# Four transformer blocks on one core: input norms as row scales, transposes of the residual itself, post-norms by row half, and an up-projection of two matmuls

## The edit

The input norm no longer makes normalized rows. X itself is transposed, each half of its columns as soon as its residual is written, partly inside the GEMM before. The row scale is applied behind the GEMMs: folded into the token-major reads, the rotary tables, the MoBA queries and keys, the epsilon of the per-head norms, or, for an MLP, as the scale's square behind the down-projection. The keys' and queries' shared norm takes one set of transposes in place of two. The post-norms are finished for 128 tokens at a time, the last unit of their GEMM running row half by row half. The up-projection runs `whi` against both activation halves in one 512-column matmul and `wlo` against the high half in a 256-column one; the two column halves of the bank are added afterwards (ScalarE copies the one, VectorE adds the other), and ReLU and square become one VectorE operation in place of ScalarE's ReLU and GpSimd's square.

```diff
 (ScalarE)
-            def norm(name):
-                for q in range(4):
-                    act.wait_ge(residual, RESIDUALS[name] - 3 + q)
-                    act.activation(JUNK[:, m], X[...], ACT.Square, accum_out=norm_ss[...]).then_inc(ss_done, 1)
-                act.wait_ge(ms_done, n + 1)
-                act.activation(norm_sd, norm_ms, ACT.Sqrt, scale=1.0 / D, bias=eps_col).then_inc(sd_done, 1)
-                act.wait_ge(rstd_done, n + 1)
-                    act.activation(XN[:, 1, s], X[:, 1, s], ACT.Copy, scale=norm_rstd[:, 1:2])
+            def square(name, q):
+                act.wait_ge(residual, RESIDUALS[name])
+                act.activation(JUNK[:, m], X[:, m, f * UN:(f + 1) * UN], ACT.Square,
+                               accum_out=norm_ss[:, m, f:f + 1]).then_inc(ss_done, 1)
+            def root(name):
+                act.activation(norm_sd, norm_v, ACT.Sqrt).then_inc(sd_done, 1)
             def mlp(i, after):
-                def rectified(t):
-                        act.wait_ge(h_lo, t0 + t - 3)
-                    act.activation(HID[:, t % 4], psum[up_bank(t)][:, 0:T], ACT.Relu).then_inc(relu_done, 1)
+                def low_half(t):
+                        act.wait_ge(up_sum, t0 + t - 3)
+                    act.activation(UPL[:, t % 4], psum[up_bank(t)][:, T:2 * T], ACT.Copy).then_inc(up_low, 1)
...
                     hi_upto(ua + 4)
-                    rectified(4 * j + 3)
+                    low_half(4 * j + 3)
+                    if 1 <= j <= 4:
+                        square(name, j - 1)
                     hidden_hi(4 * j)
...
+                if after:
+                    hi_upto(b + MLP_UNITS + 1)
+                    turn_hi(after, (0, 1))
+                    hi_upto(b + MLP_UNITS + 2)
             def post_norm(i, u_of, bank0):
+                        if n == 0 or m: act.wait_ge(unit_used, u_of(n))
+                        else: act.wait_ge(half_done, i + 1)
...
-                act.wait_ge(pms_done, i + 1)
-                act.activation(post_sd, post_ms, ACT.Sqrt, scale=1.0 / D, bias=eps_col).then_inc(psd_done, 1)
+                        if n:
+                            act.wait_ge(pms_done, 2 * i + m + 1)
+                            act.activation(post_sd[:, m:m + 1], post_ms[:, m:m + 1], ACT.Sqrt, scale=1.0 / D,
+                                           bias=norm_w[:, m:m + 1] if i % 2 else eps_col).then_inc(psd_done, 1)
 (VectorE)
             def mlp(i, after):
+                def hidden(t):
+                    dve.wait_ge(up_low, t0 + t + 1)
+                    dve.tensor_tensor(UPZ[:, t % 2], psum[up_bank(t)][:, 0:T], UPL[:, t % 4], ALU.add)\
+                        .then_inc(up_sum, 1)
+                    dve.wait_ge(up_sum, t0 + t + 1)
+                    dve.scalar_tensor_tensor(HID[:, t % 4], UPZ[:, t % 2], 0.0, UPZ[:, t % 2], ALU.max, ALU.mult)\
+                        .then_inc(square_done, 1)
                 for j in range(MLP_STEPS):
                     lo_upto(ua + 3)
+                    hidden(4 * j)
+                    hidden(4 * j + 1)
+                    hidden(4 * j + 2)
                     lo_upto(ua + 4)
+                    hidden(4 * j + 3)
                     for f in range(UK):
                         hidden_lo(4 * j + f)
                     if j:
                         lo_upto(ua + 6)
+                    if j == 5:
+                        stats(name)
...
+                    for n in range(2):
+                        if n:
+                            lo_upto(b + MLP_UNITS + 1)
+                            turn_lo(after, (0, 1))
                         dve.wait_ge(unit_used, b + MLP_UNITS - 1 + n)
                         for m in range(MT):
-                            dve.tensor_tensor(x, x, psum[2 + 2 * n + m][:, :], ALU.add).then_inc(residual, 1)
+                            dve.scalar_tensor_tensor(x, psum[2 + 2 * n + m][:, :], norm_w[:, m:m + 1], x,
+                                                     ALU.mult, ALU.add).then_inc(residual, 1)
 (TensorE)
-            def norm_turn(name):
-                for f in range(2):
-                    pe.wait_ge(xn_ready, ...); pe.wait_ge(xn_act, ...)
-                    turn(name, XN, (2 * f, 2 * f + 1))
+            def feed(name, f):
+                pe.wait_ge(residual, RESIDUALS[name] - 2 * (1 - f))
+                turn(name, X, (2 * f, 2 * f + 1))
+            def feed_by_rows(name):
+                for m in range(MT):
+                    pe.wait_ge(residual, RESIDUALS[name] - 2 + m)
+                    ... # the four transposes of banks 0 and 1 for this row half
+                feed(name, 1)
+            def spread_row(col, bank, c0, rows):
+                for m in range(MT):
+                    ins = pe.matmul(psum[bank][0:rows, c0 + m * P:c0 + (m + 1) * P],
+                                    col[:, m:m + 1].broadcast_to((P, rows)), ident[:, :], ...)
                 def up(u, j, kg):
                         if kg == 0 and t >= 4:
-                            pe.wait_ge(relu_done, t0 + t - 3)
+                            pe.wait_ge(up_sum, t0 + t - 3)
...
+                            if t == 2 and kt == 0 and i < 2:
+                                feed(name, 1)
-                            ins = passes(bank[:, 0:T], (whi, wlo), (XH, XL), ws, (slice(None), kt), ...)
+                            pe.matmul(bank[:, :], whi[ws], XHL[:, kt].rearrange("p h t -> p (h t)"), ...)
+                            ins = pe.matmul(bank[:, 0:T], wlo[ws], XH[:, kt], ...)
                 def down(u, n, j):
+                    by_rows = end and n == 1 and after is None
+                    for q in range(UK * MT):
+                        k, m = (q % UK, q // UK) if by_rows else (q // MT, q % MT)
+                        if end and n == 1 and after and q == UK:
+                            feed(after, 0)
...
-            norm_turn("kv")
-            turn("attn", XN)
-            chunk("fk", 0, "feature", ready=split_ready("kv"))
+            chunk("fk", 0, "feature", ready=split_ready("kv", False))
-            norm_turn("mlp2")
-            mlp(2)
-            norm_turn("moba")
+            chunk("reo", 1, "token", kts=2 * KT, by_rows=True)
+            feed_by_rows("mlp2")
+            mlp(2, None)
+            feed_by_rows("moba")
 (GpSimd)
-                    pool.wait_ge(relu_done, t + 1)
-                    pool.tensor_tensor(HID[:, t % 4], HID[:, t % 4], HID[:, t % 4], ALU.mult).then_inc(square_done, 1)
```

More of the change, by code:

```diff
@@ L49 @@
           "fo": "sum", "rq": "dve", "rk": "dve", "rv": "act", "rg": "act", "reo": "sum",
-          "mq": "act", "mk": "act", "mv": "act", "mo": "sum"}
+          "mq": "dve", "mk": "dve", "mv": "act", "mo": "sum"}
 MLP_STEPS = FF // UN
@@ L540, in _ @@
             act.wait_ge(eps_ready, 1)
-            norm("rwkv")
+            norm_first()
             hi_upto(1)
@@ L642, in _ @@
             hi_upto(U0["rwo"] + 4 + 1)
[L643 to L649, removed]
+            turn_hi("mlp0", (0, 1))
+            hi_upto(U0["rwo"] + 4 + 2)
+            turn_hi("mlp0", (2, 3))
+            mlp(0, "kv")
+            turn_hi("kv", (2, 3))
+            hi_upto(U0["fk"] + 3)
             turn_hi("attn")
             read_chunk("fk", 0, by_feature(fK))
+            square("kv", 0)
+            square("kv", 1)
             read_chunk("fk", 1, by_feature(fK))
+            square("kv", 2)
+            square("kv", 3)
+            fetch(ACT.Sqrt)
+            root("kv")
             act.wait_ge(acc_read["act"], READ_COUNT[CHUNK0["fk"] + 1][1])
@@ L675, in _ @@
             hi_upto(U0["fo"] + 4 + 1)
+            turn_hi("mlp1", (0, 1))
+            hi_upto(U0["fo"] + 4 + 2)
+            turn_hi("mlp1", (2, 3))
             fetch(ACT.Sqrt)
[L677 to L683, removed]
+            mlp(1, "ret")
+            square("ret", 0)
+            square("ret", 1)
+            turn_hi("ret", (2, 3))
+            square("ret", 2)
+            square("ret", 3)
+            root("ret")
             hi_upto(U0["rv"])
+            act.wait_ge(rstd_done, NORM0[TI["ret"]] + 1)
             for n in range(4):
@@ L708, in _ @@
             post_norm(0, lambda n: U0["reo"] + 4 * (n + 1), 0)
-            norm("mlp2")
-            turn_hi("mlp2")
-            mlp(2)
-            post_norm(1, lambda n: U0["mlp2"] + MLP_UNITS - 1 + n, 2)
[L714 to L719, removed]
+            turn_hi("mlp2", (0, 1))
+            hi_upto(U0["mlp2"] + 2)
+            turn_hi("mlp2", (2, 3))
+            mlp(2, None)
+            act.wait_ge(rstd_done, NORM0[TI["mlp2"]] + 1)
+            post_norm(1, lambda n: U0["mlp2"] + MLP_UNITS - 1 + n, 2)
+            turn_hi("moba", (0, 1))
+            hi_upto(U0["mq"] + 2)
+            turn_hi("moba", (2, 3))
+            for q in range(4):
+                square("moba", q)
+            hi_upto(U0["mq"] + 3)
+            root("moba")
+            hi_upto(U0["mv"] + 2)
+            act.wait_ge(rstd_done, NORM0[TI["moba"]] + 1)
```

(210 more changed lines are left out.)

123 lines of the change are left out of this document (73 added, 50 removed).

## The program it belongs to

```python
def rms_norm(x, g):                       # over the last axis, 1024
    y = x * lax.rsqrt(jnp.mean(x * x, axis=-1, keepdims=True) + 1e-6)
    return y * g

def sq_relu_mlp(h, w_in, w_out):          # 1024 -> 4096 -> 1024
    return jnp.square(jax.nn.relu(h @ w_in)) @ w_out

# layers 0 and 1 (RWKV-7; forgetting attention on keys and values of x after layer 0)
x = x + mixer(rmsnorm(x, g)); x = x + sq_relu_mlp(rmsnorm(x, mlp_g), w_in, w_out)
# layers 2 and 3 (retention, MoBA)
h = h + rms_norm(mixer(rms_norm(h, pre)), post)
h = h + rms_norm(sq_relu_mlp(rms_norm(h, mpre), w_up, w_down), mpost)
```

## Where the time went without the edit

| what | before |
|---|---|
| time, median of 3 (lowest, highest) | 1658.84 us (1655.05, 1661.38) |
| profiled execution: time, span | 1663.03 us, 1661.2 us |
| mean granted TensorE clock | 0.966 of full |
| TensorE busy | 1550.0 us (93%) |
| VectorE busy | 921.8 us (55%) |
| ScalarE busy | 697.4 us (42%) |
| GpSimd busy | 234.0 us (14%) |
| chain that ended last | PE 86%, VectorE 7%, ScalarE 5%, issue 2% |

### Its profile

One profiled execution on the slowest core, in us unless ns is written; L12 is line 12 of the kernel. 1 busy time (PEld: TensorE's weight loads), 2 busy tenths in 40 slices (PEclk: granted clock), 3 DMA queues, 4 the chain that ended last, 5 costly groups with the idle time before them and its releaser, 6 DMA issues.

```text
span 1661.2 us, 22770 instructions
## 1 busy us (share of the span) xinstructions
PE 1550.0 (93%) x9776; PEld 1389.4 (84%) x9776; DVE 921.8 (55%) x1112; ACT 697.4 (42%) x978; POOL 234.0 (14%) x176
## 2 busy tenths in 40 slices
PE   5998898888999989989999899998999989889998
PEld 5777898887999888779999898777999888679997
DVE  6577567564544545755444664355544556554454
ACT  5551100014444454555444434444544453554443
POOL 0010101110322300002222000000322200012221
PEclk9997998899999989999999999999999999999999
DMA  8320000014555533224555555434555544245552
GB/s 284 126 65 26 1 1 1 1 56 162 189 180 200 199 125 130 100 76 153 183 197 178 206 194 183 147 127 133 195 179 193 194 152 158 80 144 181 194 183 76
DMA packets 34948, 230.60 MB, mean 139 GB/s; under 512 B 4208, under 2 KB 4912, under 8 KB 8224
## 3 DMA queue, kind: packets, MB, share of 16 engines
q1 hardware_dynamic: 33040, 223.59, 39.6%
q0 software_dynamic: 1808, 5.56, 1.0%
HBM read 228.07 MB, written 1.05 MB: 138 GB/s over the span
## 4 chain that ended last, share of the span: by engine, by line
PE 86%; DVE 7%; ACT 5%; issue 2%; DMA 0%; SPq 0%; ACTq 0%; DVEq 0%
PE bank L1345 23%; PE bank L1346 22%; PE bank L1347 22%; PE bank L1608 3%; PE bank L1604 3%; PE bank L1587 3%; PE bank L1332 2%; DVE wlo L745 1%; ACT whi L390 1%; DVE arena L1051 1%; ACT arena L409 1%; PE bank L1432 1%; ACT arena L525 0%; PE bank L1724 0%; DVE arena L1116 0%
## 5 line engine op out<-in xcount | busy, mean ns | idle before, releaser
L745 DVE TENSOR_TENSOR wlo<-raw,whi 128x2048 fp32r<-128x2048 f32 x208 | 479.1, 2304 | 515.0 <-ACT whi L390 514.8
L390 ACT ACTIVATE whi<-raw 128x2048 fp32r<-128x2048 f32 x208 | 398.4, 1915 | 431.6 <-PE bank L1347 431.5
L1345 PE MATMUL bank<-XHL,whi 128*128 128x256 f32 x1536 | 439.1, 286 | 8.0 <-DVE XHL L922 4.9
L1346 PE MATMUL bank<-XHL,whi 128*128 128x256 f32 x1536 | 436.8, 284 | 0.0
L1347 PE MATMUL bank<-XHL,wlo 128*128 128x256 f32 x1536 | 436.7, 284 | 0.0
L1345 PE MATMUL bank<-whi,XHL 128*128 128x512 f32 x896 | 352.3, 393 | 11.2 <-DVE XHL L774 9.4
L1346 PE MATMUL bank<-wlo,XHL 128*128 128x512 f32 x896 | 350.1, 391 | 0.0
L1347 PE MATMUL bank<-whi,XHL 128*128 128x512 f32 x896 | 349.6, 390 | 0.0
L1253 POOL TENSOR_TENSOR arena<-arena 128x256 f32<-128x256 f32 x128 | 193.5, 1530 | 930.9 <-ACT arena L468 930.9
L1345 PEld LDWEIGHTS bank<-XHL,whi 128*128 128x128 f32 x1536 | 297.5, 194 | 10.8 <-issue 6.9
L1346 PEld LDWEIGHTS bank<-XHL,whi 128*128 128x128 f32 x1536 | 297.2, 193 | 1.0
(11 more groups left out here) (223 smaller groups left out, 1272.9 us busy)
## 6 DMA issues: line engine op xcount, KB each, us to landing
raw<-in_w_mlp SPq DMA_DIRECT2D x128, 1024.0 KB, 4.9
raw<-in_w_rv SPq DMA_DIRECT2D x8, 1024.0 KB, 4.9
raw<-in_w_rg SPq DMA_DIRECT2D x8, 1024.0 KB, 4.9
raw<-in_w_reo SPq DMA_DIRECT2D x8, 1024.0 KB, 4.9
raw<-in_w_k SPq DMA_DIRECT2D x4, 1024.0 KB, 12.9
raw<-in_w_v SPq DMA_DIRECT2D x4, 1024.0 KB, 7.6
raw<-in_w_r SPq DMA_DIRECT2D x4, 1024.0 KB, 5.0
raw<-in_w_rwo SPq DMA_DIRECT2D x4, 1024.0 KB, 5.0
```

What stands on the lines that cost most here:

```text
L390: act.activation(whi[:, u % SPLIT_RING], raw[:, u % RAW_RING], ACT.Copy).then_inc(hi_done, 1)
L745: dve.tensor_tensor(wlo[:, u % SPLIT_RING], raw[:, u % RAW_RING], whi[:, u % SPLIT_RING].bitcast(F32), ALU.subtract).then_inc(lo_done, 1)
L1345: pe.matmul(out_, xh[xs], wh[ws], start=start, stop=False)
L1346: pe.matmul(out_, xh[xs], wl[ws], start=False, stop=False)
```

## On the chip

Run time went down by 2.3%.

The changed kernel takes 1619.6 us (median of 4 runs, 1617.4 to 1619.88) against 1659.19 us before (4 runs, one more than in the table of the kernel before, 1655.05 to 1661.38): 39.6 us less, a ratio of 0.9765 with a 95% interval of 0.975 to 0.9779. The traced executions took 1619.88 and 1663.03 us, so the traces differ by 43.2 us in span, somewhat more than the medians.

The account below looks back on a forecast made before the run. The prediction took TensorE, busy for 93% of the span, as the bound. Its terms, 26 + 5.5 + 1.5 + 12 - 7.5, came to about 38 us saved: 1,620 us, with a range of 1,604 to 1,643.

Parts of the forecast that it names:

- The step of the prediction that gave 26 us: At the seven later norms: 37.1 us of TensorE waits open, four hidden behind plain residuals, post-norm waits shortened; gain 26 us.
- the 11 that I estimated: Behind the three post-norms: a TensorE wait remains for square, gain, root and two residual updates, 3.7 us each, 11 together.
- The 3.65 us that the prediction read for sixteen transposes: At the shared norm of keys and queries: the second set of transposes goes, counted as 3.65 us saved.
- The term that failed in size: the up-projection: In the up-projection: a triple takes 0.357 us, one of each width 0.345; over 1,024 triples about 12 us saved.
- The give-back: Losses set against the gains, some 7.5 us: row spreads 2, late splits at restarts 3, first MLP steps 2.5.
- The first steps of the MLPs: First step of each MLP: the fourth tile's sum queues behind a 2.30 us weight split on VectorE; loss 2.5 us.
- splits that end late: At the restarts: splits that end late were to cost 3 us.
- row spreads: On TensorE: the added row spreads were to cost 2 us.
- The second set of transposes and its wait: At the shared norm: the second transposes, 3.65 us, and their wait of 1.8 go; 5.5 in the sum.
- From the end of the last matmul to the end of the program: At the kernel's end: half of the last updates run beside the GEMM, gaining about 1.5 us.
- The strongest way to the other side: In 32 MLP steps: two more VectorE operations per hidden tile delay TensorE 1.7 us each; 54 us back, about 1,674 us.

## Afterwards

### Why the prediction was right, and which terms were off

The forecast was 1,620 us, and 1619.6 was measured. The mechanism was right, but several terms were mis-sized, one cost was left out, and the errors cancelled. That the number came within 0.4 us is luck.

**Main cause: TensorE no longer stands still at the restarts behind the norms.** In the kernel before, it waited 37.1 us at seven norms for rows to be squared, scaled and written; in the changed kernel 7.0 us of waiting for the residual are left. With 28.8 us of waits put back at those seven places and nothing else changed, the kernel took 1657.7 us, against 1619.6 as changed and 1659.19 before (ratio to before 0.9992, 0.9973 to 1.0012). The waits put back and the 7.0 us left make 35.8 of the 37.1; that the time comes out so near the one before is partly chance, as that kernel keeps the other gains and losses of the change. The step of the prediction that gave 26 us, waits hidden at the plain restarts and shortened behind the post-norms, holds: the waits fell by 30.1, because the post-norms kept 7.0 and not the 11 that I estimated. Part of it is the placing by halves: with the first half of the transposes behind the GEMM again at the four restarts without a post-norm, the kernel took 1626.1 us, 6.5 more.

**What the prediction left out: the clock behind a wait.** It counted a wait by its length. In the trace before, the granted clock was 0.55 in the 10 us behind the wait at the shared norm and 1.00 after that; in the changed kernel it is 1.00 there throughout. The waits put back cost more than their length of 28.8 us: 38.1 us by the medians, a third more, and 34.2 in the traced executions, a fifth more. The 3.65 us that the prediction read for sixteen transposes was a cost at the lower clock of 1.2 GHz: at one restart of the kernel before, where the granted clock was 1.00, the same sixteen took 1.94. The transposes ran at the lower level, wholly or in part, at six of the seven restarts before, and in part at two of the seven after, both behind post-norms. The Trainium skill ("TensorE: Matmul & The Clock Gate", the section on the clock gate) says that idleness throttles TensorE's clock from 2.4 to 1.2 GHz and that activity releases it. The trace agrees: 0.50 over the sixteen transposes behind a wait, and 1.00 once the stream has run on.

**The term that failed in size: the up-projection.** I took 12 us from the distances between starts in other streams, 0.226 us for 512 columns and 0.119 for 256. In its own stream the 512-column matmul takes 0.236, the pair 0.353 against 0.360 for three, and a step of two up units 11.29 us against 11.51: 7.0 us over the 32 MLP steps. With the wide matmul split in two again, the step was 11.51 and the kernel 1627.48 us, 7.9 more.

**The give-back was 7.5 in the sum and larger in fact, in a place that I had not named.** The first steps of the MLPs lose 2.1 us (2.5 forecast). Of splits that end late (3 forecast) one wait of 0.6 is seen, and the kernel before had one as long. But the stretch of shared keys, queries and values grew by 10.4 us, from 92.7 to 103.1. More than half of that is one wait of 5.60 us with a granted clock of 0.74 around it: the norm's statistics and root, moved behind the transposes, sit in VectorE's queue in front of the weight split for the queries, and ScalarE makes their inputs only after it has read the second key chunk. With that chain ahead of the read, the kernel took 1613.71 us, 5.9 less than as changed; with only the squares moved and not the root, the wait was still 3.93 us. With the whole chain ahead the stretch was still 96.4 us, 3.7 longer than before; it now runs 598 matmuls where it ran 580, among them half of the transposes and row spreads. What the row spreads cost (2 forecast) no run separates.

**The small terms.** The second set of transposes and its wait (5.5) are gone. From the end of the last matmul to the end of the program it was 7.4 us and is 5.6, 1.8 where 1.5 was forecast. The strongest way to the other side did not come: VectorE's two new operations per hidden tile delay TensorE by those 2.1 us in all, not by 1.7 in each of 32 steps.

**Open.** The stretch up to layer 0's output GEMM, whose work the change leaves nearly alone (2,264 matmuls before and 2,265 after), took 367.4 us in the one trace before and 360.7 to 363.5 in six traces of the changed kernel and its variants, with a granted clock of 0.92 against 0.93 to 0.95. Whether the change has any part in that, no run tells; the traced execution before was also 3.8 us above the median.

### What to carry to other kernels

Where one engine is the bound, price a place where it stands still by the wait and by the rate at which it restarts, and read the cost of what it does there from a stretch at full rate. A row scale commutes with a GEMM, so the norm's chain can leave the path; but its pieces then join in-order queues elsewhere, and each must be followed to the weight split or read that now stands behind it. Costs of an instruction form are read in the mix of forms in which it will run.

### What the runs showed of the hardware

- Seven waits of TensorE of 3.6 to 5.0 us, 28.8 us together, cost 38.1 us of time by the medians and 34.2 in the traced executions. The granted clock was 0.65 and 0.85 in the stretches around one of them; at two it stayed at 1.00, and waits of 3.6 and 3.7 us cost 4.0 and 3.9.
- A 512-column fp32r matmul, started back to back, took 0.226 us in the down-projection and 0.236 alternating with 256-column ones, which took 0.117. The Trainium skill ("TensorE: Matmul & The Clock Gate", "Back-to-back issue gap") gives about 216 ns for an isolated gap at 512 columns; the two values here lie 10 and 20 ns above it, and the measurement decides.
- Sixteen 128 x 128 float32 transposes took 3.65 us at a granted clock of 0.50 and 1.94 at 1.00, in the same trace; eight took 1.97 at 0.50 and 1.09 at 1.00.
